# Loads, group norm and modulation blocks placed in the steps of a recurrence

## The chip, the core and the metric

The kernel runs on one core of a Trainium2 chip. The metric is the device time of one execution, in microseconds (us). TensorE is written PE (its weight loads PEld), VectorE DVE, ScalarE ACT, GpSimd POOL and SyncE SP. Every engine works through its own list of instructions in order; semaphores tie the lists together. The weights stream from HBM through 16 DMA engines that all issuing engines share.

## What is computed

Two layers of a model on 256 latent tokens and 256 context tokens of width 2048, all in 32-bit floats. Each layer is modulated by rows that come from a conditioning vector. The first layer mixes by a bidirectional recurrence (16 heads of 64) beside an attention of 8 heads with a shared output projection, the second by a Fourier transform; a mixture of 16 experts follows each.

```python
for l in range(DEPTH):
    m_lat = (s_lat @ mod_w[l] + mod_b[l])[:, None, :]
    sh1, sc1, gt1, sh2, sc2, gt2 = jnp.split(m_lat, 6, axis=-1)
    h_lat = rms_norm(x, norm_mix[l]) * (1 + sc1) + sh1
    ...
    x = x + gt1 * y_lat
    ...
    x = x + gt2 * f[:n_lat].reshape(x.shape)

def rwkv7_finish(y, r, v, k_dirs, g, ln_g, ln_b, r_k):
    mu = jnp.mean(y, axis=-1, keepdims=True)
    var = jnp.mean(jnp.square(y - mu), axis=-1, keepdims=True)
    yn = ((y - mu) * lax.rsqrt(var + LNX_EPS)).reshape(bsz, t, D_A) * ln_g + ln_b
    ...
    return ((yn + bonus) * g).astype(g.dtype)
```

The product with mod_w is 2 x 2048 x 12288 numbers, 201 MB. The group norm is mu, var and yn in rwkv7_finish; bonus and the gate g follow it.

## The kernel before

The kernel is a row of stages with a barrier after each: build_mix_in, build_attend, build_recur, build_mix_out, then experts, Fourier mixing, experts.

**Modulation blocks.** The product with mod_w is cut into 48 blocks of 512 columns; a block is four quarters, each one DMA of 1024 KB (tile mring, a ring of four) and four matmuls of 512 columns that stand side by side in the array (line 454 in the first stage, 1017 in the attention stage). ACT copies a finished block out and a small DMA stores it to modp in HBM. The first 8 blocks come at the start. Blocks 8 to 35 are spread over seven of the eight "pairs" of build_mix_in (four each, pairs 0 to 6), two go with the two early attention tiles, and the last ten with the ten attention tiles of build_attend. The output projection reads all of modp back (line 1581).

**Pairs.** A pair makes two heads of the recurrence: PE runs three tiles of the input projection (line 487), low-rank products (508, 516), the small matrices of the pair before (525, 534; not in pair 0), and the four modulation blocks between them. Rings feed it: SP loads w_in tiles (three slots) and mod_w quarters (four slots), in one order written out in pair() of SP; each load waits until its slot was used.

**Attention stage.** PE runs ten tiles (line 1027), after each its block, then sums for the query scales (1048), rotations (1054), scores. DVE meanwhile inverts the triangular matrices of the recurrence (lines 208 and 213), which it finishes before it turns to the query scales (1182).

**Recurrence.** Four rounds, each for two pairs g = 0, 1, with 8 steps. A round needs two records (7184 columns of all 128 partitions, 3592 KB each) and two sets of inverses (eight DMAs of 128 KB in runs of 256 bytes), loaded one round ahead into the other of two buffers: records by SP, inverses by ACT after step 1. At a round's start PE turns values (line 1328) and forms outer products (1345). A step is the chain PE form_w (1357), DVE adds into w_rc (1461), PE form_u (1369), ACT copies into uv (1440), PE form_state (1382), DVE updates the state (1467); in steps 4 to 7 also y (1395, 1403; DVE 1485, 1487). POOL places values in uv (1313) one step ahead. p_y has two banks for each g.

**Output projection.** PE forms mean and variance of y by a matmul with blk (1628, 1631); DVE and ACT make the group norm of all eight head pairs (1673 to 1689, reciprocals at 1679) with bonus and gate loaded by one DMA of 2048 KB; SP loads modp, then 14 weight tiles of 1024 KB, then x (2048 KB), then the rest. PE runs output tiles 0 and 1 early (1642, 1646); tile 2 needs output buffer 0, and so the update of x by tile 0 (DVE, line 1711). From there PE runs tile after tile (1522), and experts are loaded as slots come free.

## Time and profile before

| | us |
|---|---|
| median of 3 runs (lowest, highest) | 2473.49 (2472.93, 2475.76) |
| profiled execution, its own time | 2476.41 |
| its span from first to last instruction | 2474.7 |
| PE busy; DVE busy; ACT busy; POOL busy | 2201.8; 878.6; 447.1; 229.4 |
| DMA, whole run | 771.82 MB, mean 312 GB/s |

In the profile a busy time is that of one engine's instructions; idle time of an engine that nobody waits for costs nothing. A timeline row gives start, length, engine, line, operation, and in brackets the idle time before it with its releaser. One fp32 matmul shows as two records.

### The profile page before, as it was taken

The page shows a single profiled execution, that of the slowest core. Times are in us where ns is not written, and L with a number is a line of the kernel's source. Part 1 is how long each engine was busy: PE and PEld are TensorE (multiplying, and loading weights), DVE is VectorE, ACT ScalarE, POOL GpSimd, SP SyncE. Part 2 cuts the span into 40 slices and gives each one's busy share as a digit, 9 for nine tenths or more (in the row PEclk, how much of TensorE's full clock was granted, in tenths as well). Part 3 has the DMA queues.
Part 4 walks back from the last instruction along what each step waited for, and adds up shares of the span by engine and source line. Part 5 has one row for each costly group of instructions (what it writes and reads, how often), then busy time and mean ns, then how long its engine had stood idle before and what let it go on. Part 6 is the DMA issues. An engine that isn't in the chain of part 4 may idle for free. (4 is left out here: it accounts for less than half of the span.)

```text
span 2474.7 us, 31930 instructions
## 1 busy us (share of the span) xinstructions
PE 2201.8 (89%) x12624; PEld 1189.7 (48%) x12624; DVE 878.6 (36%) x1843; ACT 447.1 (18%) x891; POOL 229.4 (9%) x443
## 2 busy tenths in 40 slices
PE   5599999988898886777898999999979899999996
PEld 1143444433434454555785444444468744444433
DVE  2014444477776973336112222222321212222212
ACT  2022222222221114332002111111020111111100
POOL 1101333222220001221000000000000000000000
PEclk9699999999898989787899999999989999999998
DMA  9768999988567994435535999999924379999995
GB/s 341 327 241 338 376 354 354 359 345 333 219 233 280 401 353 150 138 138 223 213 136 238 421 421 421 421 421 421 421 117 143 119 320 421 421 421 420 422 421 211
DMA packets 131503, 771.82 MB, mean 312 GB/s; under 512 B 35120, under 2 KB 41248, under 8 KB 44848
## 3 DMA queue, kind: packets, MB, share of 16 engines
q1 hardware_dynamic: 104176, 725.70, 72.5%
q0 software_dynamic: 8528, 34.62, 4.0%
q10 hardware_dynamic: 18672, 9.72, 1.6%
q8 instruction: 91, 1.49, 0.2%
q14 instruction: 36, 0.29, 0.0%
HBM read 727.18 MB, written 42.80 MB: 311 GB/s over the span
## 5 line engine op out<-in xcount | busy, mean ns | idle before, releaser
L1919 PE MATMUL p_gu<-ring,hg 128*64 128x512 f32 x2048 | 447.4, 594 | 4.1 <-DMA ring<-in_experts 4.0
L487 PE MATMUL p_in<-arena 128*128 128x512 f32 (+1 forms) x896 | 352.5, 541 | 9.4 <-DVE rkv L783 6.6
L1919 PEld LDWEIGHTS p_gu<-ring,hg 128*64 128x64 f32 x2048 | 144.7, 137 | 283.9 <-issue 283.7
L487 PEld LDWEIGHTS p_in<-arena 128*128 128x128 f32 x896 | 166.6, 193 | 202.6 <-issue 189.3
L1940 PE MATMUL p_d<-ring,uT 128*64 128x512 f32 x1024 | 226.6, 595 | 1.9 <-ACT uT L2004 1.9
L454 PE MATMUL p_mod<-arena,scol 128*32 128x512 f32 x1216 | 173.7, 657 | 53.2 <-DMA arena<-in_mod_w 29.3
L2134 DVE TENSOR_TENSOR act_g<-act_g,p_gu 64x512 f32<-64x512 f32 x32 | 22.1, 692 | 449.5 <-ACT act_g L2017 449.5
L1956 PE MATMUL p_x<-comb,mixT 128*128 128x256 f32 x512 | 127.6, 392 | 12.2 <-DVE x L2120 5.9
L1940 PEld LDWEIGHTS p_d<-ring,uT 128*64 128x64 f32 x1024 | 71.9, 137 | 137.8 <-issue 134.0
L1895 PEld LDWEIGHTS p_x<-mixT,htok 128*128 128x128 f32 x1024 | 120.1, 196 | 13.7 <-issue 11.4
L1895 PE MATMUL p_x<-mixT,htok 128*128 128x128 f32 x1024 | 123.1, 282 | 2.1 <-DVE mixT L2098 2.1
L2120 DVE SCALAR_TENSOR_TENSOR x<-p_x,mcol,x 128x256 f32<-128x256 f32 x256 | 110.2, 479 | 21.4 <-PE p_x L1956 20.9
L1956 PEld LDWEIGHTS p_x<-comb,mixT 128*128 128x128 f32 x512 | 89.1, 189 | 57.4 <-DVE x L2120 28.8
L208 DVE TENSOR_TENSOR outer<-tri 128x62 f32<-128x62 f32 (+46 forms) x234 | 113.6, 525 | 5.6 <-PEq L188 4.7
L1522 PE MATMUL p_ft_o<-mixT,ring 128*128 128x256 f32 x512 | 114.2, 381 | 1.3 <-DVE mixT L2440 1.3
L213 DVE TENSOR_TENSOR tri<-tri,outer 128x62 f32<-128x62 f32 (+46 forms) x234 | 113.5, 525 | 0.5
L1522 PE MATMUL p_out<-mixT,ring 128*128 128x256 f32 x448 | 101.9, 386 | 11.7 <-DVE x L1711 11.7
L2128 DVE COPY mixT<-p_d 64x1024 f32<-64x1024 f32 x32 | 39.3, 1227 | 197.2 <-PE p_d L1940 197.2
L1522 PEld LDWEIGHTS p_ft_o<-mixT,ring 128*128 128x128 f32 x512 | 96.1, 190 | 14.1 <-DVE mixT L2440 1.7
L454 PEld LDWEIGHTS p_mod<-arena,scol 128*32 128x32 f32 x1216 | 27.2, 113 | 151.4 <-issue 92.5
L1522 PEld LDWEIGHTS p_out<-mixT,ring 128*128 128x128 f32 x448 | 85.3, 193 | 23.4 <-issue 12.0
L2017 ACT ACTIVATE act_g<-p_gu 64x512 f32<-64x512 f32 x32 | 18.9, 590 | 424.4 <-PE p_gu L1919 424.4
(348 smaller groups left out, 2195.3 us busy)
## 6 DMA issues: line engine op xcount, KB each, us to landing
ring<-in_experts SPq DMA_DIRECT2D x384, 1024.0 KB, 18.0
arena<-in_mod_w SPq DMA_DIRECT2D x192, 1024.0 KB, 8.1
arena<-in_w_in SPq DMA_DIRECT2D x38, 1024.0 KB, 7.4
ring<-in_w_out SPq DMA_DIRECT2D x16, 1024.0 KB, 25.0
ring<-in_f_out SPq DMA_DIRECT2D x16, 1024.0 KB, 27.2
scratch_rec<-rec POOLq DMA_DIRECT2D x7, 2180.0 KB, 13.7
arena<-scratch_rec SPq DMA_DIRECT2D x4, 3592.0 KB, 13.3
rec_rc<-scratch_rec SPq DMA_DIRECT2D x4, 3592.0 KB, 16.9
```

The source lines that it names most:

```text
L208: dve.tensor_tensor(o, y[:, 0:step, step:step + 1].broadcast_to([P, step, hi - lo]), y[:, step:step + 1, lo:hi].broadcast_to([P, step, hi ...
L213: dve.tensor_tensor(y[:, 0:step, lo:hi], y[:, 0:step, lo:hi], o, ALU.add).then_inc(sem, 1)
L454: mm = pe.matmul(p_mod[32 * g:32 * g + 32, bank, :], b.scol[:, 4 * q + g, :], mring[:, q, g * NB:(g + 1) * NB], start=q == 0, stop=q == 3)
L487: mm = pe.matmul(p_in[:, bank, 0:cols.stop - cols.start], wring[:, slot, k * P:(k + 1) * P], hT[:, k, cols], start=k == 0, stop=k == KT - 1)
L1522: mm = pe.matmul(p_o[:, j % 2, 0:T], w[:, k * P:(k + 1) * P], b.mixT[:, k, :], start=k == 0, stop=k == KT - 1)
L1895: mm = pe.matmul(p_x[:, r % 2, j * 2 * CAP:(j + 1) * 2 * CAP], htok[:, tt, k * P:(k + 1) * P], hot[:, tt, 2 * pair:2 * pair + 2, :], start ...
L1919: mm = pe.matmul(p_gu[side * C:side * C + C, j % 2, :], hg[:, (j // 2) % 2, k, (j % 2) * CAP:(j % 2 + 1) * CAP], w[side][:, kk * NB:(kk + ...
L1940: mm = pe.matmul(p_d[rows, cb % 2, :], uT[:, j % 2, q, :], w[:, cb * NB:(cb + 1) * NB], start=q == 0, stop=q == 3)
L1956: mm = pe.matmul(p_x[:, r % 2, jj * T:(jj + 1) * T], f[:, k * P:(k + 1) * P], comb[:, pair % 3, :], start=True, stop=True)
L2120: ins = dve.scalar_tensor_tensor(x[:, k, :], p_x[:, r % 2, jj * T:(jj + 1) * T], mcol[:, l, 5 * KT + k:5 * KT + k + 1], x[:, k, :], ALU.mu ...
L2128: dve.tensor_copy(f[rows, D // 2:D].rearrange("p (b n) -> p b n", n=NB), p_d[C:P, :, :]).then_inc(d_dve, 1)
L2134: dve.tensor_tensor(act_g[C:P, j % 2, :], act_g[C:P, j % 2, :], p_gu[C:P, j % 2, :], ALU.mult).then_inc(u_ready, 1)
```

## The change

The four blocks of pair 0 and the last four of the attention stage are taken out there, and the last eight of the 48 blocks are formed in the recurrence: one quarter in each of its 32 steps, between form_u and form_state, from a ring of three that POOL loads. SP loads records and inverses at each round's start and, in rounds 1 to 3, bonus and gate (512 KB) of the round before. The group norm of rounds 0 to 2 is made in the steps of the round after; that of round 3 stays in the output projection. p_y gives up two banks for it. The output projection waits for the last block's store, loads x after four weight tiles, and its first two tiles take six head pairs before modp is turned into columns.

```diff
+MODS_IN = MOD_FIRST + 4 * (MOD_PAIRS - 1)
+RECUR_MODS = 8
...
             lora_load(0)
+            pair(0, mods=False)
             mod_load(MOD_FIRST)
-            with sp.Fori(0, MOD_PAIRS) as hp:
+            with sp.Fori(1, MOD_PAIRS) as hp:
...
-            for n in range(LEFT):
-                if n:
+            for n in range(12 - EARLY_TILES):
+                if 0 < n < LEFT:
...
+            for rd in range(4):
+                if rd < 3:
+                    for g in range(2):
+                        load_record(sp, *ROUNDS[rd + 1], g)
+                    for g in range(2):
+                        load_inverse(sp, *ROUNDS[rd + 1], g)
+                if rd:
+                    wait(sp, gated, rd - 1)
+                    sp.dma_start(bonus[:].rearrange("p h two t -> p h (two t)"),
+                                 d["rec"][2 * rd - 2:2 * rd, :, BONUS_AT:REC_LEN].rearrange("h p n -> p h n")
+                                 ).then_inc(bonus_in, 16)
...
+            def mod_quarter(n):
+                wait(pool, mod_used, n - 2)
+                pool.dma_start(mr[:, n % 3, :], d["mod_w"][MOD_AT + n // 4, n % 4]).then_inc(mod_full[n % 3], 16)
+
+            for n in range(3):
+                mod_quarter(n)
...
+                    step = (n * 2 + s) * 8 + i
+                    if 1 <= step and step + 2 < 4 * RECUR_MODS:
+                        mod_quarter(step + 2)
...
+                rd = n * 2 + s
+                if rd:
+                    wait(pe, sd_ready, rd - 1)
+                    pe.matmul(p_n[:], b.blk[:], y2[:, (rd - 1) * NB:rd * NB], start=True, stop=True
+                              ).then_inc(mean_ready, 1)
                 for i in range(8):
-                    forms = (form_w, form_u, form_state) + ((form_y_inner, form_y_state) if i >= 4 else ())
-                    for f in forms:
+                    for g in range(2):
+                        form_w(n, s, i, g)
+                    for g in range(2):
+                        form_u(n, s, i, g)
+                    if rd and i == 1:
+                        pe.wait_ge(sq_ready, rd)
+                        pe.matmul(p_n[:], b.blk[:], sd2, start=True, stop=True).then_inc(var_ready, 1)
+                    mod_quarter(rd * 8 + i)
+                    for g in range(2):
+                        form_state(n, s, i, g)
+                    if i >= 4:
                         for g in range(2):
-                            f(n, s, i, g)
+                            form_y(n, s, i, g)
...
-                    if i == 1 and rd + 1 < 4:
-                        for g in range(2):
-                            load_inverse(act, *ROUNDS[rd + 1], g)
+                    if rd and i == 0:
+                        act.wait_ge(cent, rd)
+                        act.activation(sd2, y2[:, (rd - 1) * NB:rd * NB], ACT.Square).then_inc(sq_ready, 1)
+                    if rd and i == 2:
+                        act.wait_ge(var_ready, rd)
+                        act.activation(sd2, p_n[:], ACT.Sqrt, scale=1.0 / C, bias=b.eps[:, 2:3]).then_inc(sd_ready, 1)
+                    if i in (3, 7):
+                        mod_out(rd * 2 + i // 4)
+                    if i == 4 or i == 0 and rd:
+                        mod_store(rd * 2 + (0 if i else -1))
+            mod_store(RECUR_MODS - 1)
...
+            def norm_part(i, q):
+
+
+                if i == 0:
+                    dve.wait_ge(mean_ready, q + 1)
+                    yq = y2[:, q * NB:(q + 1) * NB]
+                    dve.scalar_tensor_tensor(yq, p_n[:], -1.0 / C, yq, ALU.mult, ALU.add).then_inc(cent, 1)
+                elif i in (3, 4):
+                    dve.wait_ge(sd_ready, q + 1)
+                    half = sd[:, i - 3, :]
+                    own.inc(dve.reciprocal(half, half))
+                elif i == 5:
+                    own.wait()
+                    for j in range(2):
+                        h = 2 * q + j
+                        own.inc(dve.scalar_tensor_tensor(sd[:, j, :], sd[:, j, :], b.par[:, LN_G, h:h + 1],
+                                                         y2[:, h * T:(h + 1) * T], ALU.mult, ALU.mult))
+                elif i == 6:
+                    own.wait()
+                    dve.wait_ge(bonus_in, 16 * (q + 1))
+                    for j in range(2):
+                        h = 2 * q + j
+                        own.inc(dve.scalar_tensor_tensor(sd[:, j, :], sd[:, j, :], b.par[:, LN_B, h:h + 1],
+                                                         bonus[:, j, 0, :], ALU.add, ALU.add))
+                elif i == 7:
+                    own.wait()
+                    for j in range(2):
+                        own.inc(dve.tensor_tensor(b.mixT[:, 2 * q + j, :], sd[:, j, :], bonus[:, j, 1, :], ALU.mult))
+                    own.wait()
+                    dve.sem_inc(gated, 1)
...
+            sp.wait_ge(b.mod_stored_rc, 16 * RECUR_MODS)
...
-            for ot in range(SLOTS):
+            for ot in range(4):
                 ring.load(sp, d["w_out"][ot], ahead=ot)
             sp.dma_start(x[:], d["xT"]).then_inc(x_in, 16)
-            for ot in range(SLOTS, KT):
+            for ot in range(4, KT):
...
+            early = [ring.use(pe, ahead=j) for j in range(2)]
+            for j in range(2):
+                for n, k in enumerate([*range(HP, KT), *range(HP - 2)]):
+                    pe.matmul(p_o[:, j, 0:T], early[j][:, k * P:(k + 1) * P], mixT[:, k, :], start=n == 0, stop=False)
```

The matmuls of PE from the last y products of round 0 into step 1 of round 1, before the change (form_w is line 1357, form_u 1369, form_state 1382):

```order
L1403 MATMUL p_y<-arena,state 64x64 x8
L1328 MATMUL p_chain<-rec_rc,turn 128x512 x2
L1345 MATMUL p_y<-rec_rc 64x64 x32
L1345 MATMUL p_y<-arena,rec_rc 64x64 x32
L1357 MATMUL p_chain<-state,rec_rc 64x64 x8
L1369 MATMUL p_chain<-w_rc,arena 64x64 x8
L1382 MATMUL p_chain<-uv,rec_rc 64x64 x8
L1357 MATMUL p_chain<-state,rec_rc 64x64 x8
L1369 MATMUL p_chain<-w_rc,arena 64x64 x8
```

And with the change (form_w 1391, form_u 1403, form_state 1416):

```order
L1362 MATMUL p_chain<-rec_rc,turn 128x512 x2
L1379 MATMUL p_y<-rec_rc 64x64 x32
L1379 MATMUL p_y<-arena,rec_rc 64x64 x32
L1456 MATMUL p_norm_rc<-mixT,blk 128x512
L1391 MATMUL p_chain<-state,rec_rc 64x64 x8
L1403 MATMUL p_chain<-w_rc,arena 64x64 x8
L1442 MATMUL p_mod_rc<-mod_ring_rc,scol 32x512 x4
L1416 MATMUL p_chain<-uv,rec_rc 64x64 x8
L1391 MATMUL p_chain<-state,rec_rc 64x64 x8
L1403 MATMUL p_chain<-w_rc,arena 64x64 x8
L1465 MATMUL p_norm_rc<-arena,blk 128x512
L1442 MATMUL p_mod_rc<-mod_ring_rc,scol 32x512 x4
L1416 MATMUL p_chain<-uv,rec_rc 64x64 x8
```

A quarter now stands ahead of each form_state, and the two sums of the group norm ahead of step 0 and in step 1.

DMAs that SP issues in the recurrence and at the start of the output projection, before:

```order
L159 DMA rec_rc<-scratch_rec 128x7184 x2
L159 DMA arena<-scratch_rec 128x7184 x2
L159 DMA rec_rc<-scratch_rec 128x7184 x2
L1578 UNCONDITIONAL_BRANCH
L1581 DMA mload<-scratch_modp 96x4x128
L1583 DMA mload<-in_mod_b 96x128
L1581 DMA mload<-scratch_modp 96x4x128
L1583 DMA mload<-in_mod_b 96x128
L1504 DMA ring<-in_w_out 128x2048 x14
L1586 DMA x<-in_xT 128x4096
```

With the change:

```order
L161 DMA rec_rc<-scratch_rec 128x7184 x2
L168 DMA arena<-scratch_inv 64x8x64 x8
L161 DMA arena<-scratch_rec 128x7184 x2
L168 DMA arena<-scratch_inv 64x8x64 x8
L1306 DMA bonus_rc<-scratch_rec 128x2x512
L161 DMA rec_rc<-scratch_rec 128x7184 x2
L168 DMA arena<-scratch_inv 64x8x64 x8
L1306 DMA bonus_rc<-scratch_rec 128x2x512 x2
L1281 UNCONDITIONAL_BRANCH
L1686 UNCONDITIONAL_BRANCH
```

The inverses stand behind the records of their round and ahead of the bonus, on one queue.

DMAs and copies of ACT in round 0 of the recurrence, before:

```order
L1426 ACTIVATE arena<-p_chain 128x512 x2
L1433 ACTIVATE arena<-p_y 64x4x128 x8
L1440 ACTIVATE uv<-p_chain 64x128 x8
L166 DMA arena<-scratch_inv 64x8x64 x8
L1440 ACTIVATE uv<-p_chain 64x128 x24
L1426 ACTIVATE arena<-p_chain 128x512 x2
L1433 ACTIVATE arena<-p_y 64x4x128 x8
```

With the change:

```order
L1489 ACTIVATE arena<-p_chain 128x512 x2
L1496 ACTIVATE arena<-p_y 64x4x128 x8
L1503 ACTIVATE uv<-p_chain 64x128 x16
L1478 ACTIVATE arena<-p_mod_rc 128x512
L1503 ACTIVATE uv<-p_chain 64x128 x4
L1483 DMA scratch_modp<-arena 4x512
L1503 ACTIVATE uv<-p_chain 64x128 x12
```

The eight loads between ACT's copies of steps 1 and 2 are gone; a block's copy and its store have come in after steps 3 and 4.

## Rows read from the trace of the kernel before

**Rows 1.** Stretches: us, PE PEld DVE ACT POOL busy, PE clock, DMA share, GB/s.

```profile
963.90:1138.60 174.70, 125.86 (x2576) 100.40 (x2576) 55.88 (x232) 58.62 (x168) 37.87 (x131) 0.79 0.42 147
1139.50:1192.10 52.60, 31.39 (x100) 22.75 (x101) 29.19 (x44) 6.33 (x10) 2.44 (x10) 0.78 0.99 395
1192.10:1301.50 109.40, 109.38 (x546) 96.58 (x547) 13.08 (x30) 10.63 (x32) 0.00 (x0) 0.98 0.38 134
1350.00:1750.00 400.00, 396.18 (x2004) 180.47 (x2000) 84.52 (x172) 47.47 (x96) 3.79 (x10) 1.00 1.01 421
```

**Rows 2.** Timeline (start us, length us) of PE, first pair to second.

```profile
147.28 1.99 PE L487 MATMUL p_in<-arena 128*128 128x256 f32 x8 [1.60 <-DVE xg L783]
153.61 1.06 PE L454 MATMUL p_mod<-arena,scol 128*32 128x512 f32 x8 [4.33 <-DMA arena<-in_mod_w]
...
211.91 1.99 PE L487 MATMUL p_in<-arena 128*128 128x256 f32 x8 [0.21 <-DVE rkv L783]
```

**Rows 3.** Timeline of PE in the pair without modulation blocks.

```profile
633.81 17.47 PE L487 MATMUL p_in<-arena 128*128 128x256 f32 x56 [1.33 <-DVE rkv L783]
...
681.52 13.90 PE L487 MATMUL p_in<-arena 128*128 128x512 f32 x32
```

**Rows 4.** Timeline of PE, attention stage: block for tile 7 done, all blocks done.

```profile
852.21 7.17 PE L1027 MATMUL p_in_at<-arena 128*128 128x256 f32 x32
...
900.77 5.72 PE L1048 MATMUL p_pt<-ones,qsq 128*128 128x1 f32 x32
```

**Rows 5.** Timeline of DVE: end of the inversions, start of the query scales.

```profile
900.33 0.11 DVE L217 MEMSET tri<- 128x64 f32 x1
906.85 0.25 DVE L1182 RECIPROCAL q_scale<-q_scale 128x16 f32<-128x16 f32 x1 [6.41 <-ACT q_scale L1122]
```

**Rows 6.** Timeline of ACT, first recurrence round: the inverse loads.

```profile
987.59 1.14 ACT L1440 ACTIVATE uv<-p_chain 64x128 f32<-64x128 f32 x4 [10.14 <-issue]
```

**Rows 7.** Timeline of PE, recurrence: the stall, a slow step, quick steps, next round.

```profile
988.20 1.28 PE L1382 MATMUL p_chain<-uv,arena 128*64 128x64 f32 x16 [8.45 <-ACT uv L1440]
...
991.74 1.28 PE L1382 MATMUL p_chain<-uv,arena 128*64 128x64 f32 x16
...
1003.75 1.03 PE L1382 MATMUL p_chain<-uv,arena 128*64 128x64 f32 x16 [0.39 <-ACT uv L1440]
...
1007.57 1.03 PE L1382 MATMUL p_chain<-uv,arena 128*64 128x64 f32 x16 [0.39 <-ACT uv L1440]
...
1009.61 1.98 PE L1328 MATMUL p_chain<-rec_rc,turn 128*128 128x512 f32 x4
```

**Rows 8.** Stretch as in rows 1, inside the first round.

```profile
984.00:993.00 9.00, 4.63 (x64) 3.67 (x64) 2.00 (x8) 2.18 (x8) 1.61 (x6) 0.50 0.54 94
```

**Rows 9.** DMA queues of one round, 963 to 1009 us: packets, MB, share.

```profile
q1 hardware_dynamic: 288, 7.36, 39.4%
q10 hardware_dynamic: 4224, 1.05, 13.3%
```

**Rows 10.** DMA issues, KB each, us to landing: 240 to 262 us, then 270 to 284.

```profile
arena<-in_mod_w SPq DMA_DIRECT2D x5, 1024.0 KB, 6.2
...
arena<-in_mod_w SPq DMA_DIRECT2D x4, 1024.0 KB, 10.4
```

**Rows 11.** Timeline of PE: last recurrence round, output projection.

```profile
1101.17 1.98 PE L1328 MATMUL p_chain<-rec_rc,turn 128*128 128x512 f32 x4
...
1155.70 10.05 PE L1642 MATMUL p_out<-mixT,ring 128*128 128x256 f32 x32 [0.86 <-DMA ring<-in_w_out]
...
1173.13 7.30 PE L1646 MATMUL p_out<-mixT,ring 128*128 128x256 f32 x20 [4.51 <-DVE mixT L1689]
1192.11 8.93 PE L1522 MATMUL p_out<-mixT,ring 128*128 128x256 f32 x32 [11.67 <-DVE x L1711]
```

**Rows 12.** Timeline of DVE, output projection: columns copied, first update of x.

```profile
1173.33 0.35 DVE L1691 COPY mcol<-p_mcol 128x192 f32<-128x192 f32 x1
...
1191.48 0.88 DVE L1711 SCALAR_TENSOR_TENSOR x<-p_out,mcol,x 128x256 f32<-128x256 f32 x2 [14.52 <-DMA x<-in_xT]
```

More of the change, by code:

```diff
@@ L590, in pair @@
                 modulate(3, (2, 3))
-            pair(0, True)
+            pair(0, True, mods=False)
             with pe.Fori(1, MOD_PAIRS) as hp:
@@ L721, in pair @@
                 exponentials(hp, 1)
-            pair(0, True)
+            pair(0, True, mods=False)
             with act.Fori(1, MOD_PAIRS) as hp:
@@ L1570, in build_mix_out @@
     sd2 = sd[:].rearrange("p h t -> p (h t)")
[L1572 to L1574 removed]
+    yq = y2[:, 3 * NB:4 * NB]
     with nc.Block() as block:
@@ L1614, in _ @@
             act.dma_start(bg[:].rearrange("p h two t -> p h (two t)"),
[L1615 to L1622 removed]
+                          d["rec"][HP - 2:HP, :, BONUS_AT:REC_LEN].rearrange("h p n -> p h n")).then_inc(bg_in, 16)
+            act.wait_ge(cent, 1)
+            act.activation(sd2, yq, ACT.Square).then_inc(sq_ready, 1)
+            act.wait_ge(var_ready, 1)
+            act.activation(sd2, p_n[:, 0, :], ACT.Sqrt, scale=1.0 / C, bias=b.eps[:, 2:3]).then_inc(sd_ready, 1)
             turned.act(act)
@@ L1626, in _ @@
         def _(pe):
-            for q in range(4):
-                pe.matmul(p_n[:, q, :], b.blk[:], quarter(y2, q), start=True, stop=True).then_inc(mean_ready, 1)
-            for q in range(4):
-                pe.wait_ge(sq_ready, q + 1)
-                pe.matmul(p_n[:, q, :], b.blk[:], quarter(sd2, q), start=True, stop=True).then_inc(var_ready, 1)
+            pe.matmul(p_n[:, 0, :], b.blk[:], yq, start=True, stop=True).then_inc(mean_ready, 1)
+            pe.wait_ge(sq_ready, 1)
+            pe.matmul(p_n[:, 0, :], b.blk[:], sd2, start=True, stop=True).then_inc(var_ready, 1)
+            early = [ring.use(pe, ahead=j) for j in range(2)]
+            for j in range(2):
+                for n, k in enumerate([*range(HP, KT), *range(HP - 2)]):
+                    pe.matmul(p_o[:, j, 0:T], early[j][:, k * P:(k + 1) * P], mixT[:, k, :], start=n == 0, stop=False)
             pe.wait_ge(ml_in, 64)
@@ L1637, in _ @@
             mm.then_inc(mc_ready, 1)
-            early = [ring.use(pe, ahead=j) for j in range(2)]
             for j in range(2):
-                for k in range(HP, KT):
-                    pe.matmul(p_o[:, j, 0:T], early[j][:, k * P:(k + 1) * P], mixT[:, k, :], start=k == HP, stop=False)
-            for j in range(2):
-                for k in range(HP):
-                    pe.wait_ge(mix_ready, k + 1)
+                for k in (HP - 2, HP - 1):
+                    pe.wait_ge(mix_ready, k - HP + 3)
                     mm = pe.matmul(p_o[:, j, 0:T], early[j][:, k * P:(k + 1) * P], mixT[:, k, :],
@@ L2475, in build @@
     b.arena = arena = b.sb("arena", [P, ARENA], both)[:]
+    b.scol = b.sb("scol", [P, KT, 32], both)
     b.cond = b.sb("cond", [P, KT, 2], early)
-    b.scol = b.sb("scol", [P, KT, 32], early)
+    b.mod_stored_rc = b.sem("mod_stored_rc")
     b.stage = arena[:, 0:2 * NB].rearrange("p (k n) -> p k n", n=NB)
```

140 lines of the change are left out of this document (79 added, 61 removed).

## The prediction

> **What bounds the kernel now.** I read the stretches first, then timelines of the engine that others wait for. The experts run at 421 GB/s with the DMA engines full [rows 1]; none of their bytes change, and their stream goes on when the output projection has used its slots, so a shift at the projection's end passes through to the end. 421 GB/s is 2.49 us for a quarter of 1.049 MB. Four stretches are touched.
>
> Pair 0 is held by PE: 147.28 to 211.91, 64.6 us, with 4.33 us of waiting for the first quarter [rows 2]. In the attention stage PE finishes its blocks at 900.77 [rows 4] and DVE its inversions at 900.33 [rows 5], two engines level. The recurrence takes 174.7 us with DMA at 0.42 [rows 1]. It is a chain through PE, ACT and DVE, broken in each of rounds 0 to 2 by ACT, which issues eight inverse loads and comes back after 10.14 us [rows 6]; PE loses 8.45 us by it [rows 7] and its granted clock falls to 0.50, the lower of its two levels (1.2 GHz) [rows 8]. The output projection takes 52.6 us up to tile 2 with DMA at 0.99 [rows 1]: tile 2 waits 11.67 us for x [rows 11], which stands in the queue behind 14 weight tiles.
>
> **Pair 0.** Sixteen quarters go. What is left I build from the pair that has none: from 633.81 the first tile, the second and both low-rank products take 17.5 + 7.4 = 24.9 us, and the third tile 13.9 [rows 3]. Between them the sum of squares must come round through DVE and ACT, for which I put 2.2 us of waiting (estimate: the blocks covered it), 1.0 for its matmul, and 2.7 from the third tile to the next pair. Sum 44.6 against 64.6 us: 20.0 saved. Given back: SP now issues the first quarter only after the pair's last low-rank product, behind a w_in tile. That is the same empty start as before, so pair 1 waits some 3.5 us for it (4.33 measured [rows 2]) and runs its next quarter tile at the lower clock, 1.7 us. Net **-14.8 us**, bounds -10 and -17. The later pairs keep their rhythm.
>
> **Attention stage.** The last four blocks go, about 20 us of PE work between 852.21 and 900.77 that are not needed: four bare tiles of 7.1 us end near 881, the query sums near 886 [rows 4]. But DVE is late next: its inversions end at 900.33 whatever PE does, and its query scales then start at once instead of at 906.85 [rows 5]. Gain 6.4 us, and some 1.1 us where the first rotation is now ready: **-7.5 us** (-5 to -8). The other 13 us of PE time buy nothing.
>
> **Output projection.** x is now sixth in the queue, not fifteenth. Weight tile 1 ends what PE waits for at the start: before at 1155.70 [rows 11], 16 us in, with 2 MB of bonus ahead of it; now 0.5 MB, but SP first waits for the last block's store: about 14 us in (estimate). Then 28 early matmuls. Before, 16 of them took 10.05 us, starting at the lower clock [rows 11]; I take 15.4 for 28. Then the columns 2, the last four matmuls 1.8, and on DVE 3.6 us from the copy of the columns (1173.33 to about 1177) to the point where it was free for x [rows 12]. x itself has landed by 24 us (7.3 MB at 421 GB/s). Tile 2 can start 33.6 us in, against 52.6: **-19 us** (-14 to -21). The group norm that left was hidden there in part; the same wait for x ended later than it.
>
> **Recurrence.** Taken out: three ACT stalls of 8.45 us and slow steps after them (3.54 us from 988.20 to 991.74). Put in: a quarter per step, 1.06 us of PE at the full clock [rows 2], of which 0.39 fits into the gap ahead of form_state [rows 7]: 0.65 us on the chain, so a step of 3.82 becomes 4.45; two sums of 0.96. The group norm's DVE parts (the longest a reciprocal of half the size, 1.7 us, from 3.35 for a whole one) stand between w_rc and the state update, where DVE waits for PE; ACT's are behind its uv copies. I price them at nothing; if that cover were gone, some 8 us a round. By the chain alone a round would fall from 45.6 to about 41 us.
>
> It is the DMA engines that are late next. A round's records take 39.4% and the inverses 13.3% of 46 us [rows 9], 18.1 + 6.1 us. Eight quarters add 8 x 2.49 = 19.9, the bonus 1.3: **45.4 us a round** in rounds 1 and 2. And they cannot fill it all: SP may issue the next records only when the last state and y of a round are formed, and DVE stops in step 6 until the bonus has landed, which is last in SP's queue. So a round is 2.2 us to the first byte, 45.4 of transfers (all eight quarters issued by step 6 pass the inverses), 0.5 to land, 0.9 for DVE's two sums, 1.05 for the state and some 5 us of step 7 to the next turn: 55 us against 45.6.
>
> Round 0 has no bonus but starts with three quarters beside two records. Where a big store ran on POOL's queue, SP's loads of 1024 KB took 10.4 us to land instead of 6.2 [rows 10]: queues share the engines, and by descriptors, not by bytes. A record's descriptor is 28.7 KB, a quarter's 8 KB, so the quarters get 8/36.9 of 421 GB/s, 93, as long as records flow: 22.4 us, in which only two quarters land, at 977 and 989. Step 1 waits until 989, about where the ACT stall ended before (988.20); then six steps of 4.45, the first two at the lower clock 1 us longer. With 1.7 us for POOL's three issues ahead of the turn: 56 us. Round 3 has no records; before 37.4 (1101.17 to 1138.6, [rows 1, 11]), now + 8 x 0.65 + 1.9, nothing for the clock: 44.
>
> Sum 56 + 55 + 55 + 44 = 210 against 174.7: **+35.3 us**. Bounds: +12 if the queues share by bytes and overlap the inverses' overhead, +48 if PE also stays at the lower clock.
>
> **Sum.** -14.8 - 7.5 - 19.0 + 35.3 = -6.0 us on the profiled execution of 2476.4 (1.7 above its span), so 2470.4; that execution lies 2.9 above the median of the runs, 2473.5, from which I count: **2467.5 us**.
>
> **Rivals.**
> Quarters that fit (A). If the queues share by bytes, a quarter takes 5 us beside records; round 0 never starves (47.5 us), rounds 1 and 2 come to 51 since the 4096 small inverse descriptors run in the shadow of the quarters, round 3 to 42: 191.5, +17, total 2449. For it: DMA has 58% free in the recurrence [rows 1]. Against: rows 10.
>
> Cold steps (B), slower. Each DMA wait is 8 us of idle PE, and the ACT stall shows that such a wait drops the clock to 0.50 [rows 8] and that steps then take 3.54 instead of some 2.9 us. A quarter at the lower clock costs about 1 us more. If the clock stays down after each wait for a whole turn and four steps, that is 4 us each in rounds 1 to 3: +12, total 2480. It decides from a wait that reaches the outer products; for it speaks that the bonus wait falls near the round's end.
>
> By arbitration (C): an engine may drain many descriptors of one queue first. Then both records (16 descriptors on each engine) would pass ahead of the first quarter, which lands near 987; all steps wait for it and run on: round 0 three us longer, 2470.5. The Trainium skill, page "DMA: Bandwidth & Descriptors", section "Queues, rings and completion order", says just that: an engine goes round its queues and drains a packet of some 9 to 17 descriptors before it switches. Rows 10 cannot tell the two apart. The same page, "Issuing engines are not separate DMA queues", speaks against the placing on POOL as a way to more bandwidth: another issuer only saves issue time; rows 6 show what that is worth here, 10 us for eight small loads.
>
> Cover that is missing (D). Pair 1 starved for longer, or the bonus and modp small loads hold up the weight tiles: pair -8 and projection -13 instead of -14.8 and -19, total 2480.
>
> **Numbers.** Forecast with C as its neighbour 0.52 (2460 to 2476), A 0.22, B 0.16, D 0.10. The range 2449 to 2482 takes in A's centre and B and D. 0.2% is 5 us, about what a measurement here can tell from no change: below 2468.5 I put 0.27 of the forecast's 0.52 and all of A; above 2478.5 most of B and half of D. Faster 0.49, same 0.32, slower 0.19.
>
> **What would show it.** Pair 0 of some 45 us and a wait of 3 to 5 us for the first quarter in pair 1; the DVE query scales right after the inversions, with PE idle for 14 us before; in rounds 1 and 2 a DVE wait of some 8 us for the bonus load in step 6, DMA share near 0.85 or more there, rounds of 55 us and a first round with a wait for the second quarter until 22 us in; tile 2 of the projection 34 us after its start. I am wrong if rounds 1 and 2 take 50 us or less (A), if PE's clock in round 3 is 0.5 for long (B), or if DVE's group norm parts delay the state update.

## The result, and the profile after it

The changed kernel takes **2480.4 us** (median of 9 runs, 2477.2 to 2483.8) where the kernel before takes 2475.4 (9 runs, 2471.1 to 2479.8): ratio 1.0023, 95% interval 1.0014 to 1.0031. It is some 5 us slower. The forecast was 2467.5, faster; the measured time lies in its range, near the upper end (2482).

The profiled run of the changed kernel took 2477.2 us (span 2475.6), the quickest of its nine and 3.2 under its median; that of before took 2476.4, 1.0 over the nine-run median. So the two traces differ by 0.8 us and the medians by 5.0, and 4.2 us are in no comparison of the traces below.

The stretches of the changed kernel, columns as in [rows 1]: recurrence, output projection up to tile 2, behind it, experts.

```profile
941.70:1158.30 216.60, 171.47 (x2844) 104.46 (x2844) 72.32 (x258) 68.08 (x183) 55.39 (x163) 0.88 0.82 281
1159.70:1193.80 34.10, 22.25 (x88) 16.92 (x88) 10.33 (x20) 1.36 (x3) 2.37 (x10) 0.75 0.98 380
1193.90:1303.20 109.30, 109.30 (x547) 96.49 (x547) 13.04 (x30) 10.63 (x32) 0.00 (x0) 0.98 0.50 190
1350.00:1750.00 400.00, 396.18 (x2006) 180.73 (x2004) 84.52 (x172) 47.48 (x96) 3.79 (x10) 1.00 1.01 420
```

The experts are untouched. The recurrence went from 174.7 to 216.6 us at a DMA share of 0.82, the projection from 52.6 to 34.1. Tile 2 starts at 1193.9, 1.8 us later than in [rows 11].

Timeline of PE, pair 0 into pair 1, against [rows 2].

```profile
145.63 4.58 PE L490 MATMUL p_in<-arena 128*128 128x256 f32 x20 [1.60 <-DVE xg L786]
...
191.67 1.99 PE L490 MATMUL p_in<-arena 128*128 128x256 f32 x8 [2.06 <-DVE rkv L786]
197.38 1.48 PE L457 MATMUL p_mod<-arena,scol 128*32 128x512 f32 x8 [3.71 <-DMA arena<-in_mod_w]
198.79 3.22 PE L490 MATMUL p_in<-arena 128*128 128x256 f32 x8
```

Pair 0 takes 46.0 us instead of 64.6, pair 1 waits 3.71 us for its first quarter, and the tile behind it takes 3.22 us instead of 1.99: what the forecast described. The pair of [rows 3] starts 14.8 us earlier, 1.6 of which were there at 145.63 already: 13.2 us won.

Timelines of PE and of DVE at the end of the attention stage, against [rows 4, 5].

```profile
865.13 5.39 PE L1051 MATMUL p_pt<-ones,qsq 128*128 128x1 f32 x32 [0.84 <-ACT qsq L226]
870.38 3.62 PE L1057 MATMUL p_b<-q,rot 128*128 128x512 f32 x4
888.44 4.24 PE L1057 MATMUL p_b<-q,rot 128*128 128x512 f32 x4 [14.43 <-DVEq L1172]
```

```profile
885.68 0.20 DVE L1186 RECIPROCAL q_scale<-q_scale 128x16 f32<-128x16 f32 x1
885.70 0.11 DVE L219 MEMSET tri<- 128x64 f32 x1
```

PE reaches the query sums 35.6 us earlier than in [rows 4], rotates once and is then idle for 14.43 us: DVE's inversions were late next, and the query scales follow them with no wait. The stage's last product starts at 938.4, before at 960.6: 22.1 us, of which 14.4 were won ahead of it, so the stage gave 7.7.

Timeline of PE in the recurrence, against [rows 7]: start, a wait in round 0, a fast step with y, the wait in round 1.

```profile
944.95 3.36 PE L1362 MATMUL p_chain<-arena,turn 128*128 128x512 f32 x4 [4.53 <-POOLq L1328]
...
967.85 1.94 PE L1442 MATMUL p_mod_rc<-mod_ring_rc,scol 128*32 128x512 f32 x8 [4.52 <-DMA mod_ring_rc<-in_mod_w]
...
987.41 0.69 PE L1416 MATMUL p_chain<-uv,arena 128*64 128x64 f32 x16
987.92 0.29 PE L1429 MATMUL p_y<-arena,uv 128*64 128x64 f32 x4
988.14 0.33 PE L1433 MATMUL p_y<-arena,state 64*64 64x64 f32 x4
988.40 0.34 PE L1429 MATMUL p_y<-arena,uv 128*64 128x64 f32 x4
988.67 0.33 PE L1433 MATMUL p_y<-arena,state 64*64 64x64 f32 x4
...
992.30 0.69 PE L1416 MATMUL p_chain<-uv,arena 128*64 128x64 f32 x16
...
1052.06 0.88 PE L1391 MATMUL p_chain<-state,rec_rc 64*64 64x64 f32 x16 [8.67 <-DVE state L1577]
```

A fast step with y is 992.30 - 987.41 = **4.89 us**. It was 3.82 [rows 7], and 4.45 was forecast. The new thing in it is the run of short y groups: eight groups of four, one each 0.26 us, going to and fro between 128 rows (L1429) and 64 rows (L1433). The kernel before has them in two blocks (its timeline of PE):

```profile
1004.61 0.64 PE L1395 MATMUL p_y<-arena,uv 128*64 128x64 f32 x16
1005.17 0.62 PE L1403 MATMUL p_y<-arena,state 64*64 64x64 f32 x13
```

There the same products take some 1.2 us instead of 2.1. (The second row lists 13 of its 16 matmuls; the last three run beside the products after them.) The new order comes with the new PSUM layout: group norm and modulation need a bank each, so a pair's two directions share one y bank, and the code finishes one direction before it begins the other. No run shows whether it has to. I had read the diff at this place and seen only the quarter.

Steps without y, by form_state (L1416) in round 3:

```profile
1130.34 0.69 PE L1416 MATMUL p_chain<-uv,rec_rc 128*64 128x64 f32 x16
...
1133.89 0.69 PE L1416 MATMUL p_chain<-uv,rec_rc 128*64 128x64 f32 x16
```

They take 3.55 us. In the kernel before with the inverses on SP (below) they take 2.93 at the same clock, so the quarter itself costs 0.62 us a step.

Timelines of DVE and of SP's issues in rounds 1 and 2.

```profile
1050.74 0.88 DVE L1548 SCALAR_TENSOR_TENSOR arena<-arena,par,bonus_rc 128x256 f32<-128x256 f32 x2 [12.44 <-DMA bonus_rc<-scratch_rec]
...
1107.75 0.88 DVE L1548 SCALAR_TENSOR_TENSOR arena<-arena,par,bonus_rc 128x256 f32<-128x256 f32 x2 [8.74 <-DMA bonus_rc<-scratch_rec]
```

```profile
998.87 1.39 SPq L161 DMA_DIRECT2D arena<-scratch_rec  x2
1000.35 38.83 SPq L168 DMA_DIRECT2D arena<-scratch_inv  x8
1039.22 1.56 SPq L1306 DMA_DIRECT2D bonus_rc<-scratch_rec  x1
```

The wait for the bonus is there, in step 6. But SP stands 38.83 us in issuing the eight inverse loads (35.94 in round 2), so the bonus is not only last in the queue; it is issued 40 us after the round's first record, and some 11.5 us pass until DVE has it. Counted from the turn, DVE goes on after 51.0 us in round 1 and after 48.4 in round 2; 48.1 was forecast.

Timelines of PE and DVE in the projection, against [rows 11, 12].

```profile
1172.18 14.96 PE L1739 MATMUL p_out<-mixT,ring 128*128 128x256 f32 x56 [7.71 <-DMA ring<-in_w_out]
1186.98 2.37 PE L1743 MATMUL p_mcol<-ident,mload 96*128 96x96 f32 x20
1189.18 1.92 PE L1750 MATMUL p_out<-mixT,ring 128*128 128x256 f32 x8
```

```profile
1189.39 0.36 DVE L1793 COPY mcol<-p_mcol 128x192 f32<-128x192 f32 x1 [18.42 <-PE p_mcol L1743]
...
1193.24 0.88 DVE L1813 SCALAR_TENSOR_TENSOR x<-p_out,mcol,x 128x256 f32<-128x256 f32 x2 [0.22 <-DVE router_shift_sum L1806]
```

From 1159.67 to tile 2 at 1193.87 are 34.2 us; the update of x no longer waits for a DMA, but for DVE's own work on the columns.

### The profile page after: what moved, and what is told of

The parts are those of the page before. It is cut to its first block and busy times, and to the rows that moved or that the text cites. A ratio compares the mean times of both kernels' runs of the same rounds, so it can differ in the third digit from the quotient of the medians.

```text
span 2475.6 us, 31875 instructions
## 1 busy us (share of the span) xinstructions
PE 2204.1 (89%) x12624; PEld 1181.8 (48%) x12624; DVE 875.9 (35%) x1846; ACT 446.9 (18%) x891; POOL 242.2 (10%) x467
## 5 line engine op out<-in xcount | busy, mean ns | idle before, releaser
L457 PE MATMUL p_mod<-arena,scol 128*32 128x512 f32 x1088 | 156.2, 659 | 51.5 <-DMA arena<-in_mod_w 27.6
L2236 DVE TENSOR_TENSOR act_g<-act_g,p_gu 64x512 f32<-64x512 f32 x32 | 22.1, 691 | 449.4 <-ACT act_g L2119 449.4
L2230 DVE COPY mixT<-p_d 64x1024 f32<-64x1024 f32 x32 | 39.3, 1227 | 197.2 <-PE p_d L2042 197.2
L2111 ACT ACTIVATE mixT<-p_d 64x1024 f32<-64x1024 f32 x32 | 32.6, 1018 | 328.6 <-PE p_d L2042 328.6
```

Source lines behind the costliest of these rows:

```text
L457: mm = pe.matmul(p_mod[32 * g:32 * g + 32, bank, :], b.scol[:, 4 * q + g, :], mring[:, q, g * NB:(g + 1) * NB], start=q == 0, stop=q == 3)
L2111: act.activation(f[rows, 0:D // 2].rearrange("p (b n) -> p b n", n=NB), p_d[0:C, :, :], ACT.Copy).then_inc(d_act, 1)
L2230: dve.tensor_copy(f[rows, D // 2:D].rearrange("p (b n) -> p b n", n=NB), p_d[C:P, :, :]).then_inc(d_dve, 1)
```

## The experiments

Rounds are told by when the first product of each starts (the turn), the last by the projection's first product. They come from the one profiled run of each kernel, and such a run can differ by several us from another of the same code; the medians are of all runs, with the kernel before's in the same comparison. The rows "three quarter loads", "no blocks" and "no blocks, y regrouped" leave work out.

| kernel | round 0 | 1 | 2 | 3 | median us | before | ratio, 95% |
|---|---|---|---|---|---|---|---|
| before | 44.6 | 46.0 | 45.5 | 38.4 | | | |
| changed | 54.8 | 59.6 | 56.0 | 44.2 | 2480.4 | 2475.4 | 1.0014 to 1.0031 |
| bonus first | 54.9 | 47.5 | 47.1 | 44.2 | 2461.2 | 2477.3 | 0.9926 to 0.9955 |
| before, inverses on SP | 38.6 | 35.6 | 34.2 | 35.5 | 2445.4 | 2477.3 | 0.9849 to 0.9898 |
| three quarter loads | 54.5 | 42.8 | 42.8 | 44.2 | 2449.6 | 2477.3 | 0.9873 to 0.9907 |
| no blocks | 45.7 | 50.2 | 48.5 | 50.9 | 2459.1 | 2477.3 | 0.9891 to 0.9938 |
| y regrouped | 53.2 | 58.7 | 56.6 | 42.2 | 2475.9 | 2474.3 | 1.0000 to 1.0018 |
| before, y to and fro | 53.5 | 53.9 | 54.5 | 48.7 | 2509.1 | 2474.3 | 1.0131 to 1.0162 |
| before, x early | 44.8 | 45.9 | 45.8 | 38.4 | 2462.2 | 2474.3 | 0.9946 to 0.9973 |
| five blocks | 43.3 | 44.6 | 41.0 | 42.2 | 2433.8 | 2474.3 | 0.9825 to 0.9855 |
| before, two parts | 39.0 | 37.7 | 37.6 | 38.4 | 2438.4 | 2476.2 | 0.9812 to 0.9849 |
| bonus first, y regrouped | 53.6 | 50.0 | 48.6 | 42.2 | 2456.5 | 2476.2 | 0.9898 to 0.9928 |
| no blocks, y regrouped | 42.4 | 45.6 | 37.6 | 39.1 | 2423.7 | 2476.2 | 0.9766 to 0.9796 |
| five blocks, quarters cut | 45.4 | 45.5 | 43.3 | 47.2 | 2442.4 | 2476.2 | 0.9842 to 0.9872 |

**My theory after the result**: the recurrence cost more than forecast because DVE's wait for the bonus is a matter of order. **Rival**: rounds are full of transfers, and the wait would only move.

### Bonus first

```diff
             for rd in range(4):
+                if rd:
+                    wait(sp, gated, rd - 1)
+                    sp.dma_start(bonus...)
                 if rd < 3:
                     ...
-                if rd:
-                    wait(sp, gated, rd - 1)
-                    sp.dma_start(bonus...)
```

> The changed kernel, with the bonus load issued ahead of the next records and inverses instead of behind them. Theory 1 (order): DVE's waits for the bonus in step 6, 12.44 and 8.74 us in rounds 1 and 2, of which PE felt 8.67 and 5.91, go away and nothing takes their place: rounds 1 and 2 take 51 and 50 us instead of 59.6 and 56.1, and the kernel is some 14 us under the changed one (about 2466). Theory 2 (bytes): rounds 1 and 2 are filled by 45 us of transfers and their waits come back as waits for the next records or inverses at the turn: at most 4 us are won (2476 or more).

Rounds 1 and 2 lose 12.1 and 8.9 us and the kernel is 16 us faster than before, 19 under the changed one. It was the order. DVE waits for no DMA there any more; PE's largest wait in round 1 is for a quarter, 2.78 us.

### Inverses on SP alone

```diff
                 for g in range(2):
                     load_record(sp, n, s, g)
+                for g in range(2):
+                    load_inverse(sp, n, s, g)
...
-                    if i == 1 and rd + 1 < 4:
-                        for g in range(2):
-                            load_inverse(act, *ROUNDS[rd + 1], g)
```

> The kernel before, with one part of the change alone: SP issues the inverse loads behind the records, ACT none. Theory 1: each of rounds 0 to 2 loses ACT's stall (8.45 us on PE) and some 0.6 us of slow step behind it, about 27 us in all (ratio 0.989): the recurrence takes some 148 us instead of 174.7. Theory 2: the small inverse packets land late behind the records and the next round's first u product waits for them: at most 15 us are won (ratio 0.994).

This part alone is worth 31 us, more than the stall. The first three rounds are 6 to 11 us shorter. So, by 2.9 us, is round 3 (35.5 instead of 38.4), which has no inverse loads: here its granted clock is 1.00, before it is 0.82. That part is not a sure effect of the edit. The two-part run below has the same code in the recurrence, and its round 3 takes 38.4 us again. Round 3, first in this run, then in the two-part run:

```profile
1074.69:1109.00 34.31, 27.53 (x648) 21.28 (x644) 13.85 (x60) 14.60 (x42) 9.22 (x32) 1.00 0.01 3
```

```profile
1078.23:1115.50 37.27, 31.89 (x648) 25.34 (x644) 14.10 (x60) 14.60 (x42) 9.22 (x32) 0.82 0.01 2
```

The six runs of this kernel spread from 2437.7 to 2453.9 us; what decides on the clock there stays open. SP is held here too, but no one waits for it:

```profile
1004.87 0.81 SPq L159 DMA_DIRECT2D arena<-scratch_rec  x2
1005.77 22.62 SPq L166 DMA_DIRECT2D arena<-scratch_inv  x8
```

### Three loads, and no blocks

```diff
-                    if 1 <= step and step + 2 < 4 * RECUR_MODS:
-                        mod_quarter(step + 2)
...
-                pe.wait_ge(mod_full[n % 3], 16 * (n // 3 + 1))
+                pe.wait_ge(mod_full[n % 3], 16)
```

> The changed kernel, with only the first three quarters of modulation weights loaded in the recurrence and used again for all 32 (29 loads of 1.049 MB left out, so that the last eight blocks hold wrong numbers); PE, ACT and DVE do the same work. Theory 1 (transfers set the rounds): all waits for quarters and for the bonus go, rounds are 4 x 44 us, the stage falls by some 38 us, to about 2440 in all. Theory 2 (the steps themselves set them: quarters on PE's path, group norm on DVE's): the stage falls by 15 us at most, 2465.

```diff
-                    mod_quarter(rd * 8 + i)
...
-                    if i in (3, 7):
-                        mod_out(rd * 2 + i // 4)
```

> The changed kernel without its eight blocks in the recurrence: no loads, no products, no eviction; the eight parts of the result are filled from another tile by eight small stores on POOL's queue (so these blocks are left out of the computation). Group norm, bonus and SP's loads stay. Against the run with three loads the difference is what PE's products and ACT's evictions cost on the chain. Forecast by the terms of the prediction: 32 x 0.65 + 8 us at most, about 21 us less than with three loads, near 2420, and steps of 3.8 us again. Rival: the quarters' products lie in a gap, less than 8 us. Steps of more than 4 us without them would say that group norm or the y products make them longer.

Without the transfers rounds 1 and 2 take 42.8 us. With the bonus-first run that gives a ladder for them: 42.8 of chain, 4.5 for transfers (47.5, 47.1), and 12.1 and 8.9 for the order. Round 0 stays at 54.5 though only three quarters are loaded: PE waits 3.32 and 4.41 us there for the first two of them, which come beside the records. The kernel is 31 us under the changed one, less than the 38 of theory 1, since round 0 gives nothing.

The second run missed all forecasts. Instead of 21 us less than with three loads it took 2459 where that one took 2450; the intervals overlap, and one of its four runs took 2448.1, so what is sure is that nothing was won. Its mean clock was lower in all four runs (0.928 to 0.939, against 0.950 to 0.952), and in the traces its rounds 1 to 3 are 6 to 7 us longer each, at 0.64 to 0.71 instead of 1.00. The quarters' products had gone, with their copies, stores and the last three loads. In the y products of a step the groups of four were still going to and fro, now at 0.41 instead of 0.26 us each. Two runs took that up.

### The order of the y products

```diff
-                for dr in range(2):            # one pair g
-                    inner(g, dr)               # 128 rows
-                    state(g, dr)               # 64 rows
+                for dr in range(2):
+                    for g in range(2): inner(g, dr)
+                    for g in range(2): state(g, dr)
```

> The changed kernel, with the y products of steps 4 to 7 regrouped: for one direction the products of 128 rows of both pairs, then the products of 64 rows of both, instead of going to and fro for each pair and direction. The same 32 matmuls (counting halves) follow each other with 3 changes between 128 and 64 rows instead of 7. Theory 1 (each change costs PE): the profile shows a group of 4 each 0.26 us in the changed kernel, 2.07 us a step, against 1.18 us for the two groups of 16 of the kernel before, 0.15 us a change; so 0.6 us a step are won where nothing else is late, 16 steps, 9.5 us; 6 in all, since rounds 1 and 2 wait for the bonus anyway and give back part. Theory 2 (a step's length is set by DVE's y copies and the eviction, not by PE's products): no difference over 2 us.

In the cut, inner and state stand for the two products of 128 and of 64 rows. The kernel is 4.5 us under the changed one by the medians (3.5 by the ratios, whose intervals overlap a little), between the theories; rounds 0 and 3 are shorter by 1.6 and 2.0, the ones that wait for the bonus hardly. What the order costs is clearest in a fast step with y of round 3, timeline of PE in this run:

```profile
1143.68 0.69 PE L1416 MATMUL p_chain<-uv,rec_rc 128*64 128x64 f32 x16
...
1148.07 0.69 PE L1416 MATMUL p_chain<-uv,rec_rc 128*64 128x64 f32 x16
```

That is 4.39 us, where the changed kernel has 4.89: 0.50 us a step for four changes fewer, with everything else the same. The other way round, the kernel before with the changed one's order:

```diff
-                    forms = (form_w, form_u, form_state) + ((form_y_inner, form_y_state) if i >= 4 else ())
+                    forms = (form_w, form_u, form_state) + ((form_y,) if i >= 4 else ())
```

> The kernel before, with only the order of the y products taken from the changed one: for each pair and direction two products of 128 rows, then two of 64, 7 changes instead of 1. Theory 1 (each change costs PE some 0.15 us): 0.9 us more PE time in each of 16 steps, of which the wait of the next step for DVE hides none: +14 us at most, some +10 (ratio 1.004). Theory 2 (it is hidden behind DVE's and ACT's work): within 2 us of the kernel before.

+36 us by the ratio, over three times my figure. Timeline of PE and the four rounds of this run:

```profile
1050.68 0.43 PE L1393 MATMUL p_y<-rec_rc,uv 128*64 128x64 f32 x4
1051.04 0.48 PE L1397 MATMUL p_y<-rec_rc,state 64*64 64x64 f32 x4
1051.45 0.48 PE L1393 MATMUL p_y<-rec_rc,uv 128*64 128x64 f32 x4
1051.86 0.48 PE L1397 MATMUL p_y<-rec_rc,state 64*64 64x64 f32 x4
```

```profile
965.66:1176.20 210.54, 172.43 (x2576) 129.78 (x2577) 56.74 (x230) 58.40 (x168) 36.88 (x129) 0.62 0.34 120
```

A group each 0.41 us, 3.3 us a step, and the clock at 0.62 over the rounds (before: 0.79 [rows 1]). The order costs twice: PE's time at each change, and the clock, which is lower with it and makes everything else in the round longer; even the turn of round 3 takes 3.78 us instead of 1.98. Why the clock is lower with this order, no run shows.

The last of this group removes the to and fro from the kernel without blocks (both edits above):

```diff
-                    mod_quarter(rd * 8 + i)
...
-                            form_y(n, s, i, g)
+                        form_y(n, s, i)
```

> As the run without blocks (the eight blocks left out of the computation, their part of the result filled from another tile), but with the y products regrouped. It asks why that kernel was slower than the one with three loads, at a granted clock of 0.63 to 0.76 in its rounds. Theory 1: it is the changing between 128 and 64 rows in the y products that lets the clock fall where no quarter stands in the step, as in the kernel before with that order alone (0.52 to 0.67): here the clock stays near 1.0, rounds take 38 us, some 2425 in all. Theory 2: it is the missing of the quarters itself: the clock stays at 0.6 to 0.75, 2450 or more.

2459 becomes 2424, by an order of products alone. From 1050 to 1090 us, without and with the regrouping:

```profile
1050.00:1090.00 40.00, 35.28 (x568) 26.13 (x564) 19.22 (x64) 13.02 (x40) 7.01 (x24) 0.73 0.49 158
```

```profile
1050.00:1090.00 40.00, 32.70 (x696) 23.90 (x688) 20.29 (x72) 17.41 (x49) 10.24 (x35) 1.00 0.34 93
```

Rounds 0 and 1 of the regrouped run are not at the full clock either (0.66 from 970 to 1010), so theory 1 holds for rounds 2 and 3 only. In the changed kernel the quarters' products stand in each step and the clock is 0.96 in round 1 up to 1040 us, ahead of its long wait, and 1.00 in round 3: there the order costs only its first price.

### x early, alone

```diff
-            for ot in range(SLOTS):
+            for ot in range(4):
                 ring.load(sp, d["w_out"][ot], ahead=ot)
             sp.dma_start(x[:], d["xT"]).then_inc(x_in, 16)
-            for ot in range(SLOTS, KT):
+            for ot in range(4, KT):
```

> The kernel before, with x loaded behind 4 instead of 14 weight tiles of the output projection, nothing else. The wait of 11.67 us for x at tile 2 goes; late next are DVE's group norm and columns, done some 4 us ahead of x now. The prediction's reasoning says -8 to -11 (ratio 0.996), the rest of its 19 us being the group norm's and the early products' share. Rival: the time goes into a wait for the weight tiles, which are loaded at 421 GB/s whatever the order, and the experts' stream ends when it did: within 2 us.

10 us by the ratio, as expected. Tile 2 starts 40.6 us into the projection (before 52.6, changed 34.2), with no wait: of the 18.4 us that the whole change won there, 12.0 are two numbers in a loop; 6.4 are left for the moved group norm and the first tiles' new order.

### What a repaired change is worth

```diff
+ # bonus first, y regrouped, and:
-RECUR_MODS = 8
+RECUR_MODS = 5
+Q_STEPS = (2, 4, 6, 7, 9, 11, 13, 15, 17, 19, 21, 23, 24, ..., 31)
```

> A version built from the findings: the changed kernel with the bonus load first, the regrouped y products, and five blocks in the recurrence instead of eight (three go back to the attention stage, where PE was idle for 14.43 us at the end of DVE's inversions): quarters in four steps of rounds 0 to 2, in each step of round 3, the first of them issued behind POOL's constant. A round then moves 24.2 + 1.3 + 4 x 2.49 = 35.5 us of transfers instead of 45.4, less than its chain of about 40. Theory 1: rounds 41, 40, 40, 44: 165 us for the stage, 31 under the version with only the bonus first: 2430. Theory 2: the lighter steps fall to the lower clock as those without blocks did, and a round takes 46 to 48 us: 2455.

2433.8, 1.6% under the kernel before. Rounds are 43.3, 44.6, 41.0 and 42.2, a little over theory 1's, at a clock of 0.84 to 1.00 by round. The three blocks that went back to the attention stage cost little that can be seen: the recurrence starts at 945.1 us, in the last run of this section at 941.8, in the changed kernel at 941.7. Against it, two parts of the change with nothing moved:

```diff
+ # inverses on SP, and x behind 4 weight tiles: the two edits above
```

> The kernel before with two parts of the change and nothing moved: SP issues the inverse loads, and x comes behind 4 weight tiles. If the two add up (ratios 0.9874 and 0.9959), 0.9833 of the kernel before, about 2433 us, as fast as the version with five blocks: then the moving of blocks and group norm into the recurrence pays for nothing, since what it saves in front and behind (13 + 8 + 6 us) it costs in the steps. Rival: the parts are worth less together, because the recurrence's early end finds the store of modulation or the weight tiles late: 2440 or more, and the moved work is worth its cost.

0.9831 against 0.9840, intervals that overlap almost wholly. Two edits of a few lines equal this reworked version, so in it the moving of blocks and group norm into the recurrence earns nothing that can be measured: it wins some 27 us in front and behind (13.2 + 7.7 + 6.4), and the recurrence is 171.2 us long instead of 143.9 with the inverses on SP alone, or 152.8 in the two-part run, whose rounds had a clock of 0.74, 0.77, 0.77 and 0.82.

```diff
+ # bonus first and y regrouped, all eight blocks kept
```

> The changed kernel with both repairs, all eight blocks kept: bonus load first and y products regrouped. Theory 1: the regrouping was worth only 3.5 us alone because the waits for the bonus gave part of it back; with the bonus first it is worth 8: 2453 us. Theory 2: rounds 1 and 2 are now at the 45.4 us of their transfers (they took 47.5 with the bonus first), so the regrouping wins in rounds 0 and 3 only, some 4 us: 2457.

2456.5, at theory 2's figure; by the ratios the gain over bonus first alone is 6.7 us, between the two. The traces settle it only in part. Rounds 0 and 3 are shorter, as theory 2 has it. Rounds 1 and 2 are 2.5 and 1.5 us longer than with the bonus first alone (50.0 and 48.6), at a DMA share of 1.02 and 1.03: PE waits there for quarters, 1.59 to 2.20 us, twice a round, and the clock is 0.83 and 0.89 instead of 0.96. The four rounds together are no shorter in this trace, which is the slowest of its four runs (2460.3).

```diff
+                    mod_quarter(q, 0)      # products k = 0, 1
                     for g in range(2):
                         form_u(n, s, i, g)
-                    mod_quarter(q)         # k = 0 to 3
+                    mod_quarter(q, 1)      # k = 2, 3
```

> The version with five blocks, each quarter's four products cut in two halves: two ahead of the u products, where PE waits 0.36 us for DVE's w, two ahead of the state products, where it waits 0.39 us for ACT's uv. Theory 1: each half disappears in its gap by 0.36 us, so 20 quarters are 0.3 us cheaper each: 6 us under 2433.8, near 2428. Theory 2: DVE's and ACT's copies start later by as much, since the half delays what they wait for: no difference over 2 us.

In the cut, q stands for the quarter's number. Theory 1 fell: nothing is won. The kernel is 4 us slower by the ratio than the version with whole quarters, 8.5 by the medians, and its rounds are 10 us longer in the traces; the intervals of the ratios overlap, so theory 2 (within 2 us) is unlikely but not excluded by them. Timeline of PE, this run and then the version with five blocks:

```profile
1063.59 1.05 PE L1446 MATMUL p_mod_rc<-mod_ring_rc,scol 128*32 128x512 f32 x4
1064.58 0.73 PE L1404 MATMUL p_chain<-w_rc,arena 64*64 64x64 f32 x16
1065.23 1.05 PE L1446 MATMUL p_mod_rc<-mod_ring_rc,scol 128*32 128x512 f32 x4
```

```profile
1063.72 1.06 PE L1445 MATMUL p_mod_rc<-mod_ring_rc,scol 128*32 128x512 f32 x8
```

Half a quarter takes as long as a whole one. Its four products write 32 partitions each, side by side, and two of them take as long as all four, so the four run at the same time; cut in two, a quarter holds PE for twice as long.

## Why the prediction was wrong

**Pair 0: held.** -14.8 forecast, -13.2 measured, with the wait (3.71 for 3.5) and the slow tile where they were expected. The pair itself took 46.0 us for 44.6.

**Attention stage: held.** -7.7 for -7.5, and PE idle for 14.43 us before DVE's rotation.

**Output projection: the time held, in part by luck.** Tile 2 at 34.2 us for 33.6. But the terms as written add up to 35.0 along DVE (14 + 15.4 + 2 + 3.6), not 33.6. Measured along the same path they are 12.5 for the weight tile, 14.8 for the 28 matmuls, 2.4 until the copy of the columns and 3.9 on DVE: the slip in the sum and the weight tile, which came 1.5 us early, cancel.

**Recurrence: the step that failed.** +35.3 forecast, 216.6 - 174.7 = +41.9 measured, 6.6 us more. The other three gave 39.3 instead of 41.3, so -6.0 becomes +2.6 us; the earlier start at 145.63 takes off 1.6, and the traces differ by 0.8. The other 4.2 us up to the medians' 5.0 are the profiled runs' distance from their medians; where those are lost stays open, since only one run has a trace. Another 1.9 us of the distance from 2467.5 is the starting point, 2473.5 from three runs where nine gave 2475.4. By its terms:

- "A step of 3.82 becomes 4.45": 4.89. The quarter was priced right, 0.62 us a step for 0.65 in the steps without y. What the term put at nothing is the y products' new order, some 0.44 us in each of 16 steps. Regrouped, with four of the six added changes gone, they give back 0.50 us in such a step, -1.6 and -2.0 us in rounds 0 and 3, and 3.5 to 4.5 us in all with the bonus wait in place.
- "A DVE wait of some 8 us in step 6": 12.44 and 8.74 us. The place was right. Rounds 1 and 2 took 59.6 and 56.0 instead of 55, together 5.6 us of the miss. The bonus came 2.9 and 0.3 us later than forecast, and what follows it took 8.7 and 7.7 us for 7.0. SP's issue time was not in the sum: 38.83 and 35.94 us for eight small loads, where ACT took 10.14 [rows 6]. No run tells how much of it is SP's own and how much the queue's transfers, which fill the same time. Behind the wait a quarter took 1.93 us instead of 1.06, which is rival B's effect in small. The bonus-first run shows the wait itself to be worth 12.1 and 8.9.
- Round 0, 58.1 for 56 from the stage's start. PE's wait for the second quarter ended 26.1 us in (967.85 - 941.7), 25 were forecast, so the sharing of the engines was about right; the rest is four y steps of 4.89. Rival C fell: it wanted the first quarter 23 us in, and PE had it after 17.0, where my sharing by single descriptors gave 13. That sharing was an assumption; rows 10 show only that loads land later beside another queue. The Trainium skill ("DMA: Bandwidth & Descriptors", section "Queues, rings and completion order") lets an engine drain a packet of many descriptors before it turns to another queue; 17.0 lies between what rival C worked out by that rule and mine, and agrees with neither.
- Round 3, 42.9 for 44 up to the stage's end: two errors that cancel. I priced the clock at nothing, but before this round ran at 0.82, and with the change at 1.00; the same round with inverses on SP alone took 35.5 us up to the projection, also at 1.00. Against that the blocks, sums and y order cost 8.7 (44.2), more than my 7.1, and the better clock gave 2.9 back.
- "It is the DMA engines that are late next": only in part. Transfers cost rounds 1 and 2 4.5 us over the chain of 42.8. The 41 us that I gave for that chain was near.

**Rivals.** A (quarters that fit, 17 us for the recurrence) did not come in the changed kernel, but its rounds of 51 us and fewer did as soon as the bonus stood first. B named the right total (2480) by a cause that was not it: the clock did not stay down for a turn and four steps. It was back at the upper level ahead of the next turn (the turn at 1059.40 took 1.99 us, as at the full clock), 1.00 in round 3 and 0.88 over the recurrence, higher than before's 0.79. D did not happen.

## What to carry to other kernels

When a diff reorders products together with their PSUM banks, price the order, not only the products: look for groups that now go to and fro between tile shapes. Issue a load that is waited for in the middle of a round ahead of loads that are needed only in the next, and count how long the issuing engine stands in small-descriptor loads. Time a change's small parts alone before its large ones: here two edits of a few lines bought as much as the best working version of the rework.

## What was unexpected in the hardware

- A change between products of 128 and 64 rows costs PE time: 32 counted matmuls of y take some 1.2 us in two blocks, 2.1 in eight groups, 0.15 us for each of six more changes. The Trainium skill ("TensorEngine Tiling (Array Packing)", "Key Properties") says that changing the tiling mode drains the engine; the traces agree in that the time goes with the changes. With it comes a second price, the granted clock: 0.62 over the rounds where it had been 0.79, and 36 us in a kernel that does the same arithmetic.
- Taking work from PE can win nothing: without the quarters' products the clock was 0.64 to 0.71 in rounds 1 to 3, where it had been 1.00, and the kernel took 2459 us against 2450 with them. With the y products regrouped it took 2424.
- Products of 32 output partitions run four at a time: 1.05 us for two of them, 1.06 for four. The same page says that tiles can execute in parallel; the trace agrees.
- SP stood in the issue of eight loads of 128 KB for 22.6 us behind records alone, and in the changed kernel, with quarters on another queue beside them, for 33.7 to 38.8 us; ACT's took 10.1 in the middle of a round.
